# Small loads on ScalarE's queue, row vectors later, and two chunks of the first modulation on TensorE

### What is the reference?

```python
def reference(x, c, w_mod, b_mod, norm1_g, w_in, ...):
    cond = jax.nn.silu(c)                                  # (1, 1024)
    mod = cond @ w_mod[l] + b_mod[l]                       # w_mod (1024, 6 * 1024), f32
    shift1, scale1, gate1, shift2, scale2, gate2 = jnp.split(mod, 6, axis=-1)
    h = _modulate(_rmsnorm(x, norm1_g[l]), shift1, scale1) # x (1, 512, 1024)
    proj = h @ w_in[l]                                     # w_in (1024, 2048)
    ...  # four mixers on proj: convolution of width 31, block attention with a relative
         # bias, multi-scale pooling, spatial gating; per-group norm; w_out
    x = x + gate1[:, None, :] * (mixed @ w_out[l])
    h = _modulate(_rmsnorm(x, norm2_g[l]), shift2, scale2)
    x = x + gate2[:, None, :] * moe_ffn(h, ...)            # top 4 of 32 experts
    return _rmsnorm(x, final_norm_g)
```

### What was edited?

SyncE now issues only the constants ahead of the first weight loads; the twelve small loads are issued by ScalarE. GpSimd issues the seven row vectors and router loads last, after the skewed bias copies, and those now wait for the fourth projection instead of the normalised x; VectorE waits for the row vectors ahead of the attention. Chunks 5 and 6 of the first modulation go to TensorE: 16 matmuls for each, weights as the stationary operand, cond's column as the moving one, accumulating into the same 16 columns of PSUM to which the partition sums of acc0 (now six chunks) are added. VectorE normalises x after chunk 4 instead of chunk 3.

```diff
--- before.py
+++ after.py
@@ -250,7 +250,7 @@
         l_fin = [sem(f"l_fin_{t}") for t in range(NT)]
         st_bias, st_h2, st_out = (sem("st_" + n) for n in ("bias", "h2", "out"))
 
-        names = """e_act e_glu m_modA t_par c_par c_cond a_ss v_var a_sd v_xn t_bias c_bias v_mod0 m_mod0 c_mod t_hT a_hT
+        names = """p_mod0 e_act e_glu m_modA t_par c_par c_cond a_ss v_var a_sd v_xn t_bias c_bias v_mod0 m_mod0 c_mod t_hT a_hT
                    p_proj v_modB m_mod c_mod12 t_wmix c_wmix g_pw v_conv t_conv
                    v_convE g_poolT g_chain m_pool v_cen v_sgu m_sgu v_sguE s_att v_att a_att t_att a_attT o_att v_attO
                    v_cx a_silu v_mixed t_mixT v_mixT m_out v_x1 v_h2 t_h2T a_h2T m_lg v_gexp a_gexp v_memb m_cnt m_rank
@@ -276,6 +276,8 @@
         ys_r = ys_d.rearrange("(t p k) d -> t p (k d)", p=P, k=TOPK)
         out_r = out_d.rearrange("b (t p) d -> (b t) p d", p=P)
         N_PAR = 12
+        MOD_PE = (5, 6)
+        MOD_DVE = tuple(k for k in range(KC) if k not in MOD_PE)
 
         def part(t):
             return slice(P * t, P * (t + 1))
@@ -307,22 +309,15 @@
         @block.sync
         def _(sp):
             sp.dma_start(cst[:], consts_d).then_inc(l_cst, 16)
-            for r, name in ((R_C, "c"), (R_N1, "norm1_g"), (R_N2, "norm2_g"), (R_MIX, "mix_out_g"), (R_CB, "conv_b")):
-                n = a[name].shape[1] // P
-                sp.dma_start(parms[r:r + n, :], a[name].rearrange("l (r q) -> (l r) q", q=P)).then_inc(l_par, 16)
-            sp.dma_start(parms[R_BMOD:R_BMOD + 48, :], a["b_mod"].rearrange("l (r q) -> (l r) q", q=P)).then_inc(l_par, 16)
-            sp.dma_start(taps_r[:], a["conv_w"].rearrange("l t (h q) -> (l t h) q", q=P)).then_inc(l_par, 16)
-            sp.dma_start(sgub_r[:], a["sgu_b"].rearrange("l h q -> (l h) q")).then_inc(l_par, 16)
-            sp.dma_start(relb[0:NBUCK, :], a["rel_bias"]).then_inc(l_par, 16)
-            sp.dma_start(relb[NBUCK:NBUCK + 1, :], consts_d[0:1, C_ONES:C_ONES + NH]).then_inc(l_par, 16)
-            sp.dma_start(buckets, buckets_d).then_inc(l_par, 16)
-            sp.dma_start(sguw_r, a["sgu_w"].rearrange("l h i j -> i (l h) j")).then_inc(l_par, 16)
             for k in range(KC):
                 sp.dma_start(w1_slots[:, k, :].rearrange("p (g n) -> p g n", g=2), wmod_r[k][:, 0:2, :]).then_inc(l_w1[k], 16)
                 if k == 1:
                     sp.dma_start(x_sb, x_rows).then_inc(l_x, 16)
             for k in range(KC):
-                sp.wait_ge(s["v_mod0"], k + 1)
+                if k in MOD_PE:
+                    sp.wait_ge(s["p_mod0"], MOD_PE.index(k) + 1)
+                else:
+                    sp.wait_ge(s["v_mod0"], MOD_DVE.index(k) + 1)
                 sp.dma_start(w1_slots[:, k, :], win_r[k]).then_inc(l_w1[k], 16)
             for i in range(2 * KC):
                 if i >= 4:
@@ -396,17 +391,16 @@
         @block.gpsimd
         def _(pool):
 
+            pool.wait_ge(s["c_bias"], 1)
+            pool.dma_start(bias_d, bias_row).then_inc(st_bias, 16)
+            pool.wait_ge(s["p_proj"], 4)
+            pool.wait_ge(st_bias, 16)
+            for h in range(NH):
+                pool.dma_start(skew_d[h], bias_d[h:h + 1, :].to_broadcast([P, NDIST])).then_inc(st_bias, 16)
             for i, name in enumerate(("conv_norm_g", "conv_norm_b", "pool_scale", "sgu_norm_g", "sgu_norm_b")):
                 pool.dma_start(lrows[:, i, :], a[name].to_broadcast([P, GW])).then_inc(l_row, 16)
             pool.dma_start(rb_sb[:], a["router_b"].to_broadcast([P, NE])).then_inc(l_row, 16)
             pool.dma_start(rw_sb[:], a["router_w"].rearrange("l (k p) e -> p (l k) e", p=P)).then_inc(l_row, 16)
-
-            pool.wait_ge(s["c_bias"], 1)
-            pool.dma_start(bias_d, bias_row).then_inc(st_bias, 16)
-            pool.wait_ge(s["v_xn"], NT)
-            pool.wait_ge(st_bias, 16)
-            for h in range(NH):
-                pool.dma_start(skew_d[h], bias_d[h:h + 1, :].to_broadcast([P, NDIST])).then_inc(st_bias, 16)
             pool.wait_ge(st_bias, 80)
             pool.dma_start(bias_t, bass.AP(tensor=skew_d.tensor, offset=P - 1,
                                            ap=[[NDIST - 1, P], [P * NDIST, NH], [1, S]])).then_inc(l_bt, 16)
@@ -530,6 +524,16 @@
 
         @block.scalar
         def _(act):
+            for r, name in ((R_C, "c"), (R_N1, "norm1_g"), (R_N2, "norm2_g"), (R_MIX, "mix_out_g"), (R_CB, "conv_b")):
+                n = a[name].shape[1] // P
+                act.dma_start(parms[r:r + n, :], a[name].rearrange("l (r q) -> (l r) q", q=P)).then_inc(l_par, 16)
+            act.dma_start(parms[R_BMOD:R_BMOD + 48, :], a["b_mod"].rearrange("l (r q) -> (l r) q", q=P)).then_inc(l_par, 16)
+            act.dma_start(taps_r[:], a["conv_w"].rearrange("l t (h q) -> (l t h) q", q=P)).then_inc(l_par, 16)
+            act.dma_start(sgub_r[:], a["sgu_b"].rearrange("l h q -> (l h) q")).then_inc(l_par, 16)
+            act.dma_start(relb[0:NBUCK, :], a["rel_bias"]).then_inc(l_par, 16)
+            act.dma_start(relb[NBUCK:NBUCK + 1, :], consts_d[0:1, C_ONES:C_ONES + NH]).then_inc(l_par, 16)
+            act.dma_start(buckets, buckets_d).then_inc(l_par, 16)
+            act.dma_start(sguw_r, a["sgu_w"].rearrange("l h i j -> i (l h) j")).then_inc(l_par, 16)
             act.wait_ge(l_cst, 16)
             act.wait_ge(s["c_par"], 1)
             nc.scalar.activation(cond[:], pc[:, R_C:R_C + KC], ACT.Silu).then_inc(s["c_cond"], 1)
@@ -820,14 +824,14 @@
             dve.wait_ge(s["t_bias"], 1)
             V.tensor_copy(bias_row, ps[0:NH, 6:8, :].rearrange("p b m -> p (b m)")[:, 0:NDIST]).then_inc(s["c_bias"], 1)
 
-            for k in range(KC):
+            for k in MOD_DVE:
                 dve.wait_ge(l_w1[k], 16)
                 if k == 0:
                     V.tensor_scalar(acc0, w1_slots[:, 0, :], cond[:, 0:1], None, ALU.mult).then_inc(s["v_mod0"], 1)
                 else:
-                    dve.wait_ge(s["v_mod0"], k)
+                    dve.wait_ge(s["v_mod0"], MOD_DVE.index(k))
                     V.scalar_tensor_tensor(acc0, w1_slots[:, k, :], cond[:, k:k + 1], acc0, ALU.mult, ALU.add).then_inc(s["v_mod0"], 1)
-                if k == 3:
+                if k == 4:
 
                     dve.wait_ge(s["a_sd"], 1)
                     link(V.reciprocal(st[:, 8:12], st[:, 4:8]))
@@ -941,6 +945,7 @@
                                 None, ALU.mult).then_inc(s["v_attO"], 1)
 
             dve.wait_ge(l_bt, 16)
+            dve.wait_ge(l_row, 16 * 7)
             def normalise(t):
 
                 dve.wait_ge(s["a_sd"], 5 + t)
@@ -1293,8 +1298,16 @@
 
             for k in range(4):
                 turn_x(k)
-            pe.wait_ge(s["v_mod0"], KC)
-            column_sums(2, acc0, s["m_mod0"])
+            for k in MOD_PE:
+                pe.wait_ge(l_w1[k], 16)
+                for j in range(16):
+                    last = T.matmul(ps[:, 2, j:j + 1], w1_slots[:, k, P * j:P * j + P], cond[:, k:k + 1],
+                                    start=(k == MOD_PE[0] and j == 0), stop=False)
+                last.then_inc(s["p_mod0"], 1)
+            pe.wait_ge(s["v_mod0"], len(MOD_DVE))
+            for j in range(16):
+                last = T.matmul(ps[:, 2, j:j + 1], acc0[:, P * j:P * j + P], ones[:, 0:1], start=False, stop=(j == 15))
+            last.then_inc(s["m_mod0"], 1)
 
             def product(i, k):
 
```

### What does the profiler show before the change?

One profiled execution on the slowest core, in us unless ns is written; L12 is line 12 of the kernel. 1 busy time (PEld: TensorE's weight loads), 2 busy tenths in 40 slices (PEclk: granted clock), 3 DMA queues, 4 the chain that ended last, 5 costly groups with the idle time before them and its releaser, 6 DMA issues.

```text
span 1596.6 us, 22269 instructions
## 1 busy us (share of the span) xinstructions
PE 1505.1 (94%) x6803; PEld 1181.0 (74%) x6804; DVE 1404.0 (88%) x1188; ACT 1023.9 (64%) x835; POOL 225.9 (14%) x133
## 2 busy tenths in 40 slices
PE   1899988769999999999999999999999999999997
PEld 1455577657888888888888888888888888888873
DVE  4398767669999999999999999999999999999996
ACT  1113654237777777777777777777777777777772
POOL 1000653000111111111111111111111111111110
PEclk9798979779999999999999999999999999999999
DMA  9932431666899985788888889889999994888865
GB/s 335 415 141 87 170 119 50 240 264 247 368 371 373 374 369 228 310 344 342 369 370 365 372 369 371 366 335 381 373 373 382 375 379 182 331 358 367 361 225 231
DMA packets 80053, 494.24 MB, mean 310 GB/s; under 512 B 13715, under 2 KB 14455, under 8 KB 26173
## 3 DMA queue, kind: packets, MB, share of 16 engines
q1 hardware_dynamic: 48908, 331.15, 50.7%
q10 hardware_dynamic: 19008, 138.42, 21.7%
q0 software_dynamic: 12112, 24.37, 4.4%
HBM read 489.15 MB, written 25.44 MB: 322 GB/s over the span
## 4 chain that ended last, share of the span: by engine, by line
PE 86%; DVE 8%; DMA 4%; issue 1%; SPq 1%; ACT 1%; DVEq 0%; ACTq 0%; POOLq 0%
PE ps L1583 31%; PE ps L1609 23%; PE ps L1586 16%; DMA w_slots<-in_w_mod 3%; DVE arena L870 2%; PE ps L1577 2%; PE ps L1566 2%; PE ps L1444 2%; PE ps L1322 2%; PE ps L1559 2%; PE ps L1325 1%; PE ps L1655 1%; DVE arena L829 1%; PE ps L1358 1%; PE ps L1378 1%
## 5 line engine op out<-in xcount | busy, mean ns | idle before, releaser
L719 ACT ACTIVATE w_ring<-w_slots 128x2048 fp32r<-128x2048 f32 x272 | 518.0, 1917 | 235.1 <-PE ps L1586 141.6
L1133 DVE TENSOR_TENSOR w_ring<-w_slots,w_ring 128x2048 fp32r<-128x2048 f32 x272 | 616.8, 2289 | 34.4 <-ACT w_ring L719 30.1
L1583 PE MATMUL ps<-w_ring,xT 128*128 128x512 f32 x2176 | 555.9, 398 | 0.0
L1583 PEld LDWEIGHTS ps<-w_ring,xT 128*128 128x128 f32 x2176 | 406.4, 189 | 85.3 <-issue 0.6
L1609 PE MATMUL ps<-w_ring,aT 128*128 128x512 f32 x1632 | 379.1, 392 | 0.0
L1609 PEld LDWEIGHTS ps<-w_ring,aT 128*128 128x128 f32 x1632 | 304.0, 188 | 61.6
L1139 DVE TENSOR_TENSOR w_ring<-w_slots,w_ring 128x2048 fp32r<-128x2048 f32 x136 | 308.2, 2287 | 24.7 <-ACT w_ring L723 24.7
L1586 PE MATMUL ps<-w_ring,xT 128*128 128x512 f32 x1088 | 292.5, 391 | 0.0
L723 ACT ACTIVATE w_ring<-w_slots 128x2048 fp32r<-128x2048 f32 x136 | 257.3, 1924 | 53.7 <-PE ps L1586 53.7
L1586 PEld LDWEIGHTS ps<-w_ring,xT 128*128 128x128 f32 x1088 | 204.9, 188 | 43.7
L490 POOL DMA_INDIRECT ys_scratch<-arena,cur_out x33 | 71.2, 2158 | 815.4 <-ACT arena L714 815.4
(11 more groups left out here) (271 smaller groups left out, 1153.7 us busy)
## 6 DMA issues: line engine op xcount, KB each, us to landing
w_slots<-in_exp_w SPq DMA_DIRECT2D x260, 1024.0 KB, 9.9
w_slots<-in_exp_w ACTq DMA_DIRECT2D x132, 1024.0 KB, 7.9
w_slots<-in_w_mod SPq DMA_DIRECT2D x16, 1024.0 KB, 18.7
w_slots<-in_w_in SPq DMA_DIRECT2D x8, 1024.0 KB, 20.9
w_slots<-in_w_mod SPq DMA_DIRECT2D x16, 512.0 KB, 5.2
w_slots<-ys_scratch SPq DMA_DIRECT2D x4, 2048.0 KB, 12.1
w_slots<-in_w_out SPq DMA_DIRECT2D x4, 1024.0 KB, 4.8
arena<-in_x SPq DMA_DIRECT2D x1, 2048.0 KB, 14.4
```

The source lines that it names most:

```text
L719: nc.scalar.activation(w_ring[:, (k + off) % NRING, HI, :], w1_slots[:, k, :], ACT.Copy).then_inc(h_w1, 1)
L1133: V.tensor_tensor(w_ring[:, r, LO, :], w1_slots[:, k, :], w_ring[:, r, HI, :].bitcast(F32), ALU.subtract).then_inc(d_w1, 1)
L1583: T.matmul(ps[:, n, :], xT[:, x, k, :], w_ring[:, r, HI, 512 * n:512 * n + 512], start=False, stop=False)
```

### What were the times without the change?

| what | value |
|---|---|
| median of 3 runs | 1597.8 us (1597.51 to 1599.4) |
| the profiled execution: time, span | 1598.45 us, 1596.6 us |
| TensorE, VectorE, ScalarE busy over the span | 94%, 88%, 64% |
| DMA share 0 to 10, 10 to 20, 40 to 50, 100 to 120 us | 0.68, 0.99, 1.01, 0.00 |
| granted clock of TensorE 35 to 38.5, 38.5 to 42, 42 to 57, 57 to 60, 60 to 63 us | 1.00, 0.92, 0.50, 0.75, 1.00 |
| small loads issued by SyncE ahead of the first weight load | 1.2 to 7.1 us |
| convolution on VectorE, end | 130.10 us |

### Faster or slower?

Slower: a run takes 1.1% more time than it did.

The changed kernel takes 1615.29 us (median of 4 runs, 1614.26 to 1615.87) against 1598.07 us (4 runs, 1597.51 to 1599.4): the ratio is 1.0106, 95% interval 1.0088 to 1.0123. It is 17.2 us slower.

What follows compares the result with a forecast made beforehand. The prediction took the end of the base projections, set by TensorE and VectorE's convolution together, as the bound. An earlier sum (3.2 us) and full-clock projections (2.3 us) took 5.5 us off 1597.8: 1592.3 us, range 1588.5 to 1597.3 us.

Steps and rivals of the forecast that it cites:

- let VectorE begin at 18.8 us: First modulation: VectorE starts at 18.8 us, no longer waits, and ends its work at 34.9 us.
- its way to end slower: Start: small loads sharing engines with 1 MB weight loads land 6 us or more later, half clock behind; 1600.5 us, chance 0.07.
- 16 us from the normalised x to the sum: TensorE, first modulation: rows ready near 32.5 us, sum taken to end at 48.5 instead of 51.7 us, 3.2 us gained.
- full clock, 3.5 us for a group of 16 matmuls (x32): TensorE, two chunks and final sum: each 32 matmuls about 3.5 us at full clock, against 6.99 us at half.
- the 2.3 us that the prediction booked for projections at full clock: Start of projections: TensorE already in steady work, so the first eight save 2.8 us, of which 2.3 us counted.
- VectorE's work from its start to the last chunk: First modulation on VectorE: 1.26 + 5 x 2.4 + 2.74 = 16 us of work, from 18.8 to 34.9 us.
- What moves the end of the projections moves the kernel: First 130 us: everything after follows in order, so only what moves the end of the base projections counts.
- The wait of the last input weights' loads for TensorE: DMA queue: last input weights' loads wait for TensorE near 40 and 43 us, a bubble of 1 to 4 us.
- The prediction's best case, the clock that holds: TensorE, first modulation: the sum ends at 46.4 us if the clock holds, near 52 us if it falls around 40 us.

### Why was the prediction wrong?

**The main cause.** The twelve small loads, moved to ScalarE's queue, land 14.5 us later (29.38 instead of 14.90 us), and VectorE cannot begin the first modulation without them. This edit alone, made in the kernel before, took it from 1597.26 to 1613.52 us (ratio 1.0106, 95% interval 1.0081 to 1.0130), the ratio of the whole change. Putting the loads back into SyncE's queue in the changed kernel brought it from 1615.29 us to 1600.78 us.

**The step that failed first** was the start of the first modulation, and with it of the sum over the partitions that gives shift and scale: the prediction let VectorE begin at 18.8 us as before, because it took the small loads to land as before. In the kernel before they stood ahead of the weights in one queue. In the changed kernel they stand in a second queue beside eight 1 MB loads and x. The prediction named this as its way to end slower, but priced it at 6 us and, with all of TensorE's matmuls at half clock behind it, at 1600.5 us; it was 14.5 us and 1615.3 us. That price was too low even by the prediction's own terms: rows of x ready at 32.5 + 6 us, 3.4 us of turning and three groups at 7 us each end the sum at 62.9 us, 11 us after the kernel before, near 1609 us.

**Why so late.** Three runs bear on it. With the weights held until the small loads were complete, these landed at 7.72 us from the same queue, so the queue is not slow by itself. With the 62-row load of the convolution's taps split into 48 and 14 rows they landed at 20.99 us. And in the changed kernel, while the 4 KB packets of x moved (10 to 15 us), the weights' queue and the small loads' queue moved 437 and 436 packets; from 20 to 29.4 us, beside the 8 KB packets of the weights, the small loads' queue moved 55 packets in 1.0% of the engines' time. The records of single packets in that trace show these as two interleaved series, each with one packet about every 0.34 us; a weight packet of 8 KB took 0.31 us and a small one of 512 bytes 0.03 us, which together are 0.34 us. So each small packet lets one weight packet pass, and the engines with the most small packets end last: the loads issued behind the taps wait there too. That the two engines of this tail are those of the taps is inferred from the effect of the split: 27 packets fewer on each, estimated at 0.34 us, are 9.2 us, and 8.4 us were measured.

The Trainium skill, page "DMA: Bandwidth & Descriptors", section "Queues, rings and completion order", says that each DMA engine takes turns between its queues packet by packet; the runs agree. The same section calls 9 to 17 descriptors typical for a packet; in these traces a turn of the small loads was a single packet of 512 bytes. The same page, section "Why a DMA increments its semaphore by 16 and not by 1", says that a load uses the largest number of engines up to 16 that divides the slowest dimension of both its sides, and that each of these engines ends its share with a write to the semaphore; as the instruction carries that dimension, 62 rows or 31 taps of 2, this would give two engines or one. The trace does not name the engines of a load, but it has 100 packets of 4 bytes on this queue, and 128 with the taps split; by this rule the other eleven loads account for 98, which leaves two engines for the taps, and 16 + 14 for its two parts.

**The two chunks on TensorE were mis-sized.** Two of the eight chunks of the first modulation went from VectorE to TensorE. The prediction gave TensorE 16 us from the normalised x to the sum (32.5 to 48.5 us) and hoped for full clock, 3.5 us for a group of 16 matmuls (x32). It took 20.8 us in the changed kernel (47.33 to 68.16 us) and 24.0 us with the small loads on time (31.02 to 54.97 us). The two chunks, 32 one-column matmuls of two instructions each, took 10.54 and 13.65 us, and the final 16 matmuls took 6.96 us both times. The same 16 took 3.63 us at full clock later in the changed kernel (143.13 us), so 13.65 and 6.96 us are half-clock times throughout, and 10.54 us is a mixture. The granted clock of the changed kernel:

```profile
50.00:53.00 3.00, 3.00 (x22) 3.00 (x20) 0.00 (x0) 0.00 (x0) 0.00 (x0) 1.00 0.00 0
53.00:56.00 3.00, 3.00 (x25) 3.00 (x25) 0.00 (x0) 0.00 (x0) 0.00 (x0) 0.86 0.16 22
56.00:59.00 3.00, 3.00 (x16) 3.00 (x16) 0.00 (x0) 0.00 (x0) 0.00 (x0) 0.50 0.83 325
...
71.00:74.00 3.00, 3.00 (x5) 1.13 (x4) 1.71 (x2) 0.40 (x1) 0.00 (x0) 0.50 1.03 434
74.00:77.00 3.00, 3.00 (x10) 1.44 (x9) 2.85 (x2) 0.31 (x1) 0.00 (x0) 0.73 1.03 434
```

The columns are the stretch, its length, busy time and count of TensorE, its weight loads, VectorE, ScalarE and GpSimd, the granted clock, DMA share and GB/s. TensorE ran 22 and 25 instructions in the first two stretches and 16 in the third, so the chunks began near full clock. TensorE is busy throughout, and the clock still falls to 0.50 (1.2 GHz) at about 55 us, among the one-column matmuls, and comes back about 6 us into the projections. So the 2.3 us that the prediction booked for projections at full clock did not exist: the first eight took 6.73 us, against 6.38 us before. On VectorE the same two chunks cost 4.7 us. With row vectors later and small loads on SyncE, the kernel took 5.8 us less than before with all chunks on VectorE (1591.44 against 1597.26 us, 95% interval 3.5 to 9.4 us) and 2.8 us more with two of them on TensorE (1600.78 against 1597.94 us, interval 0 to 3.5 us): TensorE's share of the work costs 8.7 us by the medians, and 8.0 us at the group after the projections (132.68 against 124.71 us).

**What was right.** VectorE's work from its start to the last chunk was put at 16 us, and it was 16.2 us (33.32 to 49.54 us), without a wait for weights. What moves the end of the projections moves the kernel: the sum came 16.4 us later, the group after the projections 16.5 us, the kernel 17.2 us. The wait of the last input weights' loads for TensorE did leave the DMA engines mostly idle (107 GB/s from 50 to 60 us, a longer gap than the 1 to 4 us foreseen), and this cost nothing: VectorE was through with the second modulation at 90.9 us and then waited 9.46 us for the projections. The later row vectors and bias copies, with x normalised one chunk later, are the part that pays, 5.8 us, hidden in the changed kernel under the two losses: -5.8 + 8.7 + 14.4 = 17.3 us, where 14.4 us is what remains between 2.8 us with the small loads on SyncE and 17.2 us with them on ScalarE. At the start of the group after the projections the same three steps are -5.4 + 8.0 + 13.9 = 16.5 us. The three steps are taken in this order; in another one the shares differ (the chunks cost about 10 us beside the late loads).

### What carries over to other kernels?

A small load that starts the critical chain belongs ahead of the large ones in their own queue, or complete before they start: a few microseconds of issue time saved on a second queue cost 14 us of waiting here. Count the small loads' packets on the busiest engine, not their bytes, and price each at one packet of the large neighbour. Look also at what shares a counter: cond needs only c, the first of the twelve loads, yet it waited for all of them; a counter of its own for the loads that VectorE needs was not tried here. Before work is handed to an idle engine, compare the time of one unit there, as measured durations of that kind of instruction give it, with what the busy engine takes: 6.8 us for a chunk against 2.4 us here.

### What did the runs show of the hardware?

- The granted clock in the rows can read 1.00 while the work runs at half rate. With the small loads back on SyncE the stretch of the final sum reads as below, but its 16 one-column matmuls (x32) took 6.96 us, the same as at a granted 0.50 in the changed kernel; at full clock the same group took 3.63 us there (143.13 us). The trace of that run has its first record of the clock near 60 us, so the 1.00 ahead of it rests on no record.

```profile
48.00:55.00 7.00, 6.97 (x33) 6.88 (x33) 0.00 (x0) 0.00 (x0) 0.00 (x0) 1.00 0.82 312
```

  The kernel before had the same trap: its clock reads 1.00 at 35 to 38.5 us, though the first record of its trace stands near 38 us and 16 turns of 128 columns took 3.37 us there, 0.21 us each, against 0.15 us each at full clock (4 in 0.60 us at 76.06 us in the changed kernel). The prediction's best case, the clock that holds, rests on that reading. The Trainium skill, page "TensorE: Matmul & The Clock Gate", section "Seeing it yourself", warns that clock events in traces were seen to be unreliable on trn2; in these traces they are missing at the start. Durations decide.
- TensorE can be busy without a gap and still run at 1.2 GHz. In the changed kernel the clock fell to 0.50 at about 55 us, in the middle of 17 us of back-to-back one-column matmuls (50.80 to 68.16 us), and stayed there to their end; it reached 1.00 by 76 us, about 6 us into the projections. With the small loads back on SyncE 20.5 us of such matmuls (34.49 to 54.97 us) took half-clock durations throughout, 0.21 to 0.22 us an instruction.
- Taking 0.78 MB of row-vector and router loads out of the first stretch moved the small loads' landing from 14.9 to 7.8 us (with small loads and weights on SyncE both times). In the kernel before GpSimd's queue held 78.3% of the engines' time from 5 to 10 us and moved 0.50 MB in it:

```profile
q0 software_dynamic: 194, 0.50, 78.3%
q1 hardware_dynamic: 194, 0.09, 6.6%
```
